# RWKV head norm: centring moved from Y to V, and the order of the steps behind the recurrence

**Profiler page.** One profiled execution on the slowest core, in us unless ns is written; L12 is line 12 of the kernel. 1 busy time (PEld: TensorE's weight loads), 2 busy tenths in 40 slices (PEclk: granted clock), 3 DMA queues, 4 the chain that ended last, 5 costly groups with the idle time before them and its releaser, 6 DMA issues.

```text
span 2283.0 us, 51042 instructions
## 1 busy us (share of the span) xinstructions
PE 2202.5 (96%) x22812; PEld 1867.3 (82%) x22812; DVE 1092.4 (48%) x1562; ACT 804.8 (35%) x1388; POOL 467.9 (20%) x595
## 2 busy tenths in 40 slices
PE   7999998999899999999999999999998999999997
PEld 6888887877699965788888888888886667888886
DVE  5433325767566555843332563333274537433323
ACT  4333313565233343533331343332142424433320
POOL 2111112420223223511110221110151204111102
PEclk9999999999999999999999999999999779999999
DMA  4323321320000012232232122232132012323311
GB/s 160 130 93 105 123 88 38 131 68 20 13 4 4 4 57 94 80 124 99 100 127 88 50 100 102 103 121 102 56 92 84 1 37 75 111 93 118 127 52 38
DMA packets 29099, 183.43 MB, mean 80 GB/s; under 512 B 3232, under 2 KB 8160, under 8 KB 9936
## 3 DMA queue, kind: packets, MB, share of 16 engines
q1 hardware_dynamic: 28032, 178.79, 22.3%
q0 software_dynamic: 848, 1.37, 0.3%
HBM read 174.31 MB, written 4.30 MB: 78 GB/s over the span
## 4 chain that ended last, share of the span: by engine, by line
PE 85%; DVE 10%; ACT 3%; POOL 1%; issue 1%; DMA 0%; SPq 0%; DVEq 0%; POOLq 0%; ACTq 0%
PE psum L289 67%; PE psum L1634 6%; DVE arena L355 2%; DVE arena L403 1%; PE psum L1625 1%; PE psum L381 1%; PE psum L2527 1%; PE psum L2526 1%; PE psum L2513 1%; PE psum L1658 1%; DVE arena L393 1%; DVE arena L331 1%; DVE split L264 1%; PE psum L2357 1%; DVE h L360 1%
## 5 line engine op out<-in xcount | busy, mean ns | idle before, releaser
L289 PE MATMUL psum<-x,split 128*128 128x256 f16 (+1 forms) x5568 | 638.7, 276 | 7.1 <-POOL x L422 5.5
L289 PEld LDWEIGHTS psum<-x,split 128*128 128x128 f16 x5568 | 542.9, 98 | 99.3 <-issue 15.1
L289 PE MATMUL psum<-x,split_more 128*128 128x256 f16 (+1 forms) x2496 | 287.1, 276 | 2.5 <-DVE x L2625 1.5
L289 PE MATMUL psum<-x,arena 128*128 128x256 f16 (+2 forms) x2448 | 281.1, 276 | 7.6 <-DVE arena L657 6.8
L725 POOL TENSOR_TENSOR arena<-arena 128x256 f16<-128x256 f32 (+1 forms) x176 | 120.4, 684 | 797.6 <-ACT arena L574 797.6
L289 PEld LDWEIGHTS psum<-x,split_more 128*128 128x128 f16 x2496 | 244.6, 98 | 39.6 <-issue 1.9
L289 PEld LDWEIGHTS psum<-x,arena 128*128 128x128 f16 (+1 forms) x2448 | 240.2, 98 | 43.1 <-DVE arena L264 7.3
L264 DVE SCALAR_TENSOR_TENSOR split<-stage,split 128x2048 f16<-128x2048 f32 (+1 forms) x77 | 189.9, 2467 | 157.4 <-ACT split L258 157.4
L289 PE MATMUL psum<-arena,split 128*128 128x256 f16 (+1 forms) x2304 | 261.6, 275 | 0.0
L289 PEld LDWEIGHTS psum<-arena,split 128*128 128x128 f16 x2304 | 225.4, 98 | 35.0 <-issue 2.5
L652 DVE SCALAR_TENSOR_TENSOR arena<-psum,arena 128x256 f32<-128x256 f32 (+1 forms) x176 | 75.5, 429 | 311.1 <-ACT arena L568 306.4
(11 more groups left out here) (220 smaller groups left out, 2601.6 us busy)
## 6 DMA issues: line engine op xcount, KB each, us to landing
stage<-in_w_gu SPq DMA_DIRECT2D x88, 1024.0 KB, 4.9
stage<-in_w_down SPq DMA_DIRECT2D x32, 1408.0 KB, 6.1
stage<-in_w_rkv SPq DMA_DIRECT2D x12, 1024.0 KB, 5.0
stage<-in_w_out SPq DMA_DIRECT2D x4, 1024.0 KB, 4.7
stage<-in_w_q SPq DMA_DIRECT2D x4, 1024.0 KB, 4.8
stage<-in_w_o SPq DMA_DIRECT2D x4, 1024.0 KB, 5.7
h_spill<-h SPq DMA_DIRECT2D x1, 2112.0 KB, 12.0
out<-h SPq DMA_DIRECT2D x8, 256.0 KB, 2.1
```

The lines of the kernel that those rows point to most:

```text
L289: last = pe.matmul(o, wt(wp, k), xs(xp, k), start=(k == 0 and wp == 0 and xp == 0), stop=(k == tiles - 1 and wp == 1))
```

**Old kernel.**

| what | us |
|---|---|
| median time, 3 runs | 2287.49 |
| time of the profiled execution, its span | 2284.82, 2283.0 |
| first product of the epilogue starts (chain of waits) | 818.44 |
| the recurrence's last Y copied (chain of waits, ScalarE, 817.91 and 0.39) | 818.30 |
| last product of the steps ends, TensorE then waits | 869.84 |
| first product of the output projection starts | 877.84 |
| one variance product, one inverse product (chain of waits) | 0.56, 0.62 to 0.65 |
| two waits of TensorE inside the steps (chain of waits) | 836.29 to 839.82, 848.58 to 851.56 |
| granted clock, 818 to 870 us; 870 to 880; 880 to 890 | 1.00; 0.55; 0.94 |
| TensorE, VectorE busy, share of the span | 96%, 48% |

**Computes.**

```python
# layer 0: FFN, RWKV-7 mixer, FFN; layer 1: FFN, attention, FFN
def step(S, inp):                       # 16 heads of 64
    r_t, w_t, k_t, v_t, a_t, b_t = inp
    sa = jnp.einsum('bhij,bhj->bhi', S, a_t)
    S = S * w_t[:, :, None, :] + sa[..., None] * b_t[:, :, None, :] + v_t[..., None] * k_t[:, :, None, :]
    return S, jnp.einsum('bhij,bhj->bhi', S, r_t)
...
mu = jnp.mean(y, axis=-1, keepdims=True)                 # over the 64 of a head
var = jnp.mean(jnp.square(y - mu), axis=-1, keepdims=True)
y = ((y - mu) * lax.rsqrt(var + GN_EPS)).reshape(B, L, C)
y = y * ln_w.astype(f32) + ln_b.astype(f32)
bonus = jnp.sum(rh * kh * r_k.astype(f32), axis=-1, keepdims=True) * vh
y = y + bonus.reshape(B, L, C)
return (y.astype(h.dtype) * g) @ w_out
```

**Modification.** The constant by which V is turned from feature-major to token-major is no longer the identity but identity minus 1/64, so V has no mean within a head in the recurrence; the bonus still uses V as it was. The means of Y and the VectorE operation that subtracted them are gone. Two variances are computed in each of the first 8 steps, the inverses begin at step 5 in place of 11, 11 of the 16 (in place of 8) come ahead of the output projection, and three weight splits (in place of one) lie inside the steps. In a step VectorE takes the bonus first, then the gating of the tile before.

```diff
-                    turn("Vt", chunk(v_all, n), n)
+                    turn("Vt", chunk(v_all, n), n, "centre")
...
+            FIRST = 5
+            HERE = 2 * KT - FIRST
...
-                y_done(e)
-
-                def mean(i):
-                    s, k = tiles[i]
-                    if i >= 2:
-                        e.wait_ge(yc_dve, i - 1)
-                    e.matmul(at(i, 2 + i % 2), c("heads"), t(y_all, s, k), start=True, stop=True).then_inc(mean_pe, 1)
...
-                mean(0)
-                mean(1)
                 for i in range(2 * KT):
                     gate(i)
                     bonus(i)
-                    variance(i)
-                    if i + 2 < 2 * KT:
-                        mean(i + 2)
+                    if i < KT:
+                        if i == 0:
+                            y_done(e)
+                        variance(2 * i)
+                        variance(2 * i + 1)
                     if i >= FIRST:
                         inverse(e, i - FIRST)
-                for i in range(2 * KT - FIRST, KT):
-                    inverse(e, i)
-
-            FIRST = 11
...
                 scaled(0)
                 scaled(1)
+                square(0)
+                square(1)
                 for i in range(2 * KT):
                     if i + 2 < 2 * KT:
                         scaled(i + 2)
-                    square(i)
-                    if i == 4:
-                        split_hi(e, jobs[0])
-                    if i == 8:
-                        deviation(0)
-                    if i >= FIRST + 1:
+                    if i in (4, KT):
+                        deviation(i // KT)
+                    if i + 1 < KT:
+                        square(2 * i + 2)
+                        square(2 * i + 3)
+                    if i in (3, 6, 9):
+                        split_hi(e, jobs[i // 3 - 1])
+                    if i > FIRST:
                         high(e, i - FIRST - 1)
...
                 for i, (s, k) in enumerate(tiles):
-                    e.wait_ge(mean_pe, i + 1)
-                    e.scalar_tensor_tensor(out=t(y_all, s, k), in0=at(i, 2 + i % 2), scalar=-1.0 / HD, in1=t(y_all, s, k),
-                                           op0=ALU.mult, op1=ALU.add).then_inc(yc_dve, 1)
+                    e.wait_ge(b_pe, i + 1)
+                    e.tensor_tensor(t(v_all, s, k), at(i, i % 2), t(v_all, s, k), ALU.mult).then_inc(bon_dve, 1)
                     if i:
                         with_gate(i - 1)
-                    e.wait_ge(b_pe, i + 1)
-                    e.tensor_tensor(t(v_all, s, k), at(i, i % 2), t(v_all, s, k), ALU.mult).then_inc(bon_dve, 1)
-                    if i == 5:
-                        split_lo(e, jobs[0])
-                    if i == 9:
-                        inverted(0)
+                    if i in (4, 9):
+                        inverted(i // KT)
                     if i >= FIRST:
                         normed(e, i - FIRST)
+                    if i in (3, 6, 10):
+                        split_lo(e, jobs[i // 3 - 1])
                 with_gate(2 * KT - 1)
-                for i in range(2 * KT - FIRST, KT):
-                    normed(e, i)
-                inverted(1)
-                split_lo(e, jobs[1])
...
-    put("m1", two(level(1)))
+    put("centre", two(np.eye(HD) - 1.0 / HD))
```

More of the change, by code:

```diff
@@ L66 @@
 _at = 0
-for _n, _w in [("ident", P), ("ones", P), ("heads", P), ("eye", HD), ("m1", HD), ("m1T", HD)] + \
+for _n, _w in [("ident", P), ("ones", P), ("heads", P), ("eye", HD), ("centre", HD), ("m1T", HD)] + \
         [(f"m{_k}T", HD) for _k in range(2, 6)] + [("strictT", HD), ("inclT", HD), ("pick", 4 * KT - 2)]:
@@ L1651, in corner, with turn @@
                     return last
-                def turn(n, src, i):
+                def turn(n, src, i, by="eye"):
                     o = whole(n)
@@ L1657, in turn @@
                         for p0 in (0, HD):
-                            last = e.matmul(o[p0:p0 + HD, q], src[p0:p0 + HD, q, :], c("eye", p0, p0 + HD),
+                            last = e.matmul(o[p0:p0 + HD, q], src[p0:p0 + HD, q, :], c(by, p0, p0 + HD),
                                             start=True, stop=True)
@@ L1952, in epilogue @@
             b_act, b_pool, b_pe, bon_dve = (sem(n) for n in ("rk_scaled", "rk_products", "bonus_sums", "bonus"))
-            mean_pe, yc_dve, sq_act, var_pe = (sem(n) for n in ("y_means", "y_centred", "y_squares", "y_variances"))
+            sq_act, var_pe = sem("y_squares"), sem("y_variances")
             sd_act, sd_dve = sem("y_deviations"), sem("y_inverses")
@@ L2006, in pe @@
                     bonus(i)
-                    variance(i)
-                    if i + 2 < 2 * KT:
-                        mean(i + 2)
+                    if i < KT:
[3 more added lines that the diff above has]
+                        variance(2 * i + 1)
                     if i >= FIRST:
                         inverse(e, i - FIRST)
-                for i in range(2 * KT - FIRST, KT):
-                    inverse(e, i)
-            FIRST = 11
             def inverse_bank(i):
-                if i >= KT:
-                    return 6 + i % 2
-                return 4 if i < 2 * KT - FIRST else i % 2
+                return (2 if i < HERE else 6) + i % 2
             def inverse(e, i):
@@ L2025, in inverse @@
                 e.wait_ge(sd_dve, s + 1)
-                if i == 2 * KT - FIRST:
-                    e.wait_ge(bon_dve, 2 * KT)
-                if i == KT:
+                if i == HERE:
                     e.wait_ge(yg_dve, 2 * KT)
-                if 0 < i < 2 * KT - FIRST:
-                    e.wait_ge(yn_dve, i)
-                elif i % KT >= 2:
+                if i >= 2:
                     e.wait_ge(yn_dve, i - 1)
@@ L2037, in second_pe @@
             def second_pe(e, q):
-                if q % 4 == 0 and q // 4 < KT:
-                    inverse(e, KT + q // 4)
+                if q % 4 == 0 and HERE + q // 4 < 2 * KT:
+                    inverse(e, HERE + q // 4)
             def act(e):
@@ L2051, in square @@
                     s, k = tiles[i]
-                    e.wait_ge(yc_dve, i + 1)
                     if i >= 2:
@@ L2067, in act @@
                         scaled(i + 2)
-                    square(i)
-                    if i == 4:
-                        split_hi(e, jobs[0])
-                    if i == 8:
-                        deviation(0)
-                    if i >= FIRST + 1:
-                        high(e, i - FIRST - 1)
[L2075 to L2079, removed]
+                    if i in (4, KT):
[6 more added lines that the diff above has]
+                    if i > FIRST:
+                        high(e, i - FIRST - 1)
+                high(e, HERE - 1)
             def high(e, i):
@@ L2085, in high @@
                 e.activation(x16[:, 0, k, a:a + m], zz[:, i % 3, 0:m], ACT.Copy).then_inc(z_act, 1)
+            late = [range(HERE, HERE + 3), range(HERE + 3, 2 * KT)]
             def second_act(e, j):
                 if j < 2:
-                    for i in range(4 * j, 4 * j + 4):
-                        high(e, KT + i)
+                    for i in late[j]:
+                        high(e, i)
                 if j == 0:
@@ L2145, in second_dve @@
                 if j < 2:
-                    for i in range(4 * j, 4 * j + 4):
-                        normed(e, KT + i)
-                    split_lo(e, jobs[j + 2])
+                    for i in late[j]:
+                        normed(e, i)
+                if j == 0:
+                    split_lo(e, jobs[3])
             def pool(e):
@@ L2157, in pool @@
                         rest(e, i - FIRST - 2)
-                for i in range(2 * KT - FIRST - 2, KT):
+                for i in range(HERE - 2, HERE):
                     rest(e, i)
@@ L2169, in second_pool @@
                 if j < 2:
-                    for i in range(4 * j, 4 * j + 4):
-                        rest(e, KT + i)
+                    for i in late[j]:
+                        rest(e, i)
             def sync(e):
@@ L2184, in first @@
                     e.wait_ge(sd_act, 2)
-                    e.wait_ge(yn_dve, KT)
+                    e.wait_ge(bon_dve, 2 * KT)
+                    e.wait_ge(yn_dve, HERE)
                 e.wait_ge(z_pool, k + 1)
```

**Estimate beforehand.** TensorE set the epilogue's pace; after the change most steps would wait on VectorE. Minus 1.9 (inverses), minus 2 (clock), plus about 1 made some 3 us less: 2284.5 us, 2277 to 2290 in 8 cases of 10.

**After the run.** New time over old: 1.0075, so slower.

The changed kernel takes 2304.24 us (median of 6 runs, 2295.52 to 2306.76), the kernel before in the same comparison 2285.16 us (6 runs, 2279.89 to 2288.39): ratio 1.0075, 95% interval 1.0058 to 1.0092. It is slower by 0.75%, outside the range of 2277 to 2290.

A forecast was written before the change was run, and what follows sets the result against it.

The forecast's parts named there:

- the term for the clock: At the output projection's start: shorter wait before it, clock may not fall to 0.55, first 12 products lose nothing; about 2 us gained.
- the strongest way to the other side: Epilogue steps: splits block VectorE while ScalarE squares, loops grow, clock falls in many short waits; 2293 us; slower given 0.11.
- the 11.1 us of the means: Epilogue: 16 means taken off TensorE, 11.1 us busy, 0.66 each in the chain; not all expected to be seen.
- This loop: Epilogue step: gate, bonus sum, bonus and gating in turn, 3.2 us with handovers; most steps wait on VectorE, 16 about 52 us.
- The projection's start: End of epilogue: steps plus splits and reciprocals put the output projection's start at 876 to 880 us, near the old 877.84.
- two waits of TensorE of about 3 us: Epilogue before the change: TensorE's chain of products, 818.44 to 869.84 us, said to be broken by two such waits for VectorE.

**Why the prediction was wrong.**

**The main cause.** The changed kernel is slower because TensorE runs half of the steps at 1.2 GHz in place of 2.4. In its profile the granted clock is 0.50 from 850 us to the end of the steps, where it was 1.00 before. Eight steps take 4.8 us each, where a like step at the full clock takes 3.2; the output projection starts 12.7 us later. With 148 f16 products added between the steps, whose results nothing reads, and nothing else changed, the clock stayed at 1.00 in the profile and the kernel took 2284.43 us against 2304.24. Its ratio to the kernel before is 0.9996 (0.9986 to 1.0007), and in all ten of its runs the mean clock was like that of the kernel before (0.972 to 0.977 against 0.972 to 0.976): with the clock held, the whole loss is gone. This is shown. The profiled execution of the changed kernel accounts for 11.5 us of the loss; where the rest of the 19 us between the medians lies was not traced.

**The step that failed** is the term for the clock. The prediction counted it as a gain of about 2 us ("the wait at the end is shorter, so the clock may not fall"), and expected the steps at the full clock throughout. It is the other way round: at the end the clock was already down, and the term is a loss of about 13 us. The fall in the steps was named as the strongest way to the other side, but priced at 2293 us. By rows that were at hand it could have been priced higher: the first 12 products of the projection took 2.83 us at the low clock against 1.50 at the full one, and TensorE's own 2.4 us in each of the last eight steps, doubled, are 1.6 us more than the 3.2 us expected of a step, 13 us in all.

**What held.** That the 11.1 us of the means would not come back as time in the new order was right. The gate on TensorE waits for a gating on VectorE that now stands behind the bonus of the tile before. This loop was put at 3.2 us a step; it measures 3.37 in the early steps of the changed kernel (gates at 824.80 and 828.17), and 3.21 in a later one at the full clock, with the splits put back. The projection's start was put at 876 to 880 us by waits alone. With the clock held by the added f16 products it was 882.30, with 24 of those, 2.6 us, ahead of the last inverse, and behind a last Y that came 1.3 us later than in the changed kernel (819.57 against 818.24). The VectorE operations cost what they did (432 and 483 ns).

**A misreading of the profile before.** The prediction, and the table ahead of it, speak of two waits of TensorE of about 3 us in the steps before. Those are stretches in which the chain of waits passes through other engines. TensorE had other products to run there. In its timeline of the kernel before, the idle time in the first of them is the 0.56 us in this row:

```profile
839.82 0.63 PE L1990 MATMUL psum<-arena,cst 128*16 128x272 f32 x2 [0.56 <-ACT arena L2055]
```

In the second it is 0.14 us (851.42 to 851.56). Nor did taking out the means alone make long waits: with the centring alone the only one inside the steps is this.

```profile
836.71 0.72 PE L1992 MATMUL psum<-h 128*128 128x272 f32 x2 [0.46 <-DVE arena L2099]
```

The real waits of 2.47 and 1.56 us in the changed kernel come with the splits inside the steps: with VectorE's order put back alone they are 2.52 and 1.22 us, with the splits put back alone none is over 0.80.

**The centring is not at fault.** Alone, in the old order of the steps, it gives 2279.37 us, ratio 0.9969 (0.9956 to 0.9983), with the clock at 1.00 to the end of the steps. The loss comes with the reordering.

**What stays open** is which part of the reordering costs the clock. With the splits back in their old places the kernel took 2294.11 us (ratio 1.0042), with VectorE's old order 2298.00 (1.0049), with both 2291.15 (1.0024), against 1.0075 of the changed kernel. So these orders are a good part of the lost time, but in each profile the clock fell inside the steps all the same. With both put back TensorE waited only 0.45 us there, and lost the clock; with the centring alone it waited 0.46 us once, at about the same place, and kept it. What still differs between these two is that two variances are taken per step and inverses begin at step 5, with what VectorE and ScalarE do for them, and so which products follow each other. That was not tried alone. The Trainium skill, on the page "TensorE: Matmul & The Clock Gate" (A second HAM failure mode: psum-queue depth-cycling), says of one kernel that short idles between groups of products, from cycling through PSUM banks, made the clock go up and down between its levels. The traces agree with the going down (after idles of 0.45, 0.92 and 1.56 us). Inside the steps it came up again in one of them only, with VectorE's order put back alone. That cycling through banks is the reason here, no run shows.

**What to carry to other kernels.**

Time saved on a busy TensorE can be lost to its clock: before counting it as a gain, ask what the engine will do in its place, and price the steps at both levels of the clock, with durations from rows at either level. Read waits of an engine from its own timeline; a stretch of the chain that passes through another engine is not an idle engine. And when a change moves several orders at once, time the plain part by itself: here the centring alone was the gain.

**What the runs showed of the hardware that was not expected.**

Being busy did not always bring the clock back. With both orders put back TensorE shows 10.00 us busy in each 10 us from 840 to 870, in f32 products of its steps, at 0.50 all the time. In the changed kernel it came back while the f16 products of the projection ran, between 894.54 (12 products in 2.83 us) and 898.25 (1.50 us). Yet with VectorE's order alone put back it came back in f32 products of the steps too, once: a bonus sum took 1.27 us at 837.93, and the gate at 841.79 took 0.73 again. And the return varies: before, one group of 12 ran at the low clock, with the centring alone five. A part of any gain ahead of the projection can be lost there.
